# Hybrid decoder trunk on one core: untransformed residual into the transposes, the pre-norm factor applied later, sublayer ends in halves, the memory split once, four slots of split weights

## The chip, the core and the metric

The kernel runs on one core of a Trainium2 chip. The metric is the time of one execution in microseconds (us). TensorE is PE in the profile (PEld is its weight load), VectorE is DVE, ScalarE is ACT, GpSimd is POOL, SyncE is SP.

## The reference

Two layers of four sublayers each run on 256 tokens of width 1024. Every sublayer is `x += f * rmsnorm(Sub(rmsnorm(x, g_pre)), g_post)`, all in float32:

```python
def rmsnorm(x, g):
    xf = x.astype(jnp.float32)
    y = xf * lax.rsqrt(jnp.mean(xf * xf, -1, keepdims=True) + EPS)
    return (y * g.astype(jnp.float32)).astype(x.dtype)
def swiglu(x, wg, wu, wd):
    return (jax.nn.silu(x @ wg) * (x @ wu)) @ wd
...
    for l in range(DEPTH):
        h = rmsnorm(x, g[0])
        x = x + 0.5 * rmsnorm(swiglu(h, ffn_w_gate[l, 0], ffn_w_up[l, 0], ffn_w_down[l, 0]), g[1])
        h = rmsnorm(x, g[2])     # mixer: layer 0 MLA and mLSTM side by side, layer 1 sparse attention (DSA)
        ...
        x = x + rmsnorm(y, g[3])
        h = rmsnorm(x, g[4])
        y = memory_cross_attention(h, rmsnorm(mem, mem_norm_g[l]), xa_wq[l], xa_wk[l], xa_wv[l], xa_wo[l])
        x = x + rmsnorm(y, g[5])
        h = rmsnorm(x, g[6])
        x = x + 0.5 * rmsnorm(swiglu(h, ffn_w_gate[l, 1], ffn_w_up[l, 1], ffn_w_down[l, 1]), g[7])
```

The FFN width is 2816. The factor of the pre-norm, one number for each token, commutes with the products of `h` with a weight, since each product is linear in `h`. The cross-attention keys and values are products of the normalised memory (256 rows) with two weights for each layer.

## The kernel before, in words

The sublayers are numbered 0 to 7: FFN 0, mixer 1, cross-attention 2, FFN 3, FFN 4, mixer 5 (DSA), cross-attention 6, FFN 7. The tokens are two tiles of 128, t = 0 and 1.

**Products.** Each float32 operand of a large product is kept as two fp32r tiles, a rounded one (hi) and the rest (lo), and a product is three matmuls: hi by hi, hi by lo, lo by hi. Weights come in chunks of 128 x 2048 (1 MB): SP loads a chunk into one of two `raw` slots, ACT writes `w_hi` (`hi_half`, L1094), DVE writes `w_lo` (`lo_half`, L1616), and the raw slot is free for the load of the chunk after next. Split chunks lie in `RING` = 3 slots, and `hi_half` waits until PE has used the chunk three places before. `split_to(c)` in the code of an engine issues the splits up to chunk c, so where it stands sets that engine's order of work. Every engine has its program written out by hand and runs it in that order; semaphores link them.

**FFN.** There are 11 pairs of 256 hidden columns. A pair p is chunks G.p (gate), U.p (up) and D.p (down). PE does G.0, U.0, then for each p G.(p+1), U.(p+1), D.p, and last D.9 and D.10 by token tile (`last_downs`). ACT applies silu to the gate bank (L1158), DVE multiplies with the up bank (`gate_up`, L1686), ACT and DVE split the result (L1162, L1691).

**Sublayer end and next beginning (`boundary` on ACT, DVE; `begin` on PE).** PE finishes the output sums of tile 0, then of tile 1. For each tile ACT squares the 1024 sums (L1115), POOL makes the post-norm factor (L541, L543), DVE multiplies with the gain row (`gained`, L1648) and adds to x (`residual`, L1655). ACT squares the new x, POOL makes the pre-norm factor, DVE scales x by it into `xn` (`input_rows`, L1629), and PE transposes `xn` (`input_transposes`, L746, eight 128 x 128 pieces). ACT and DVE read the transposed input with the gains, one 128 x 128 piece at a time, into `h_hi` (L1123) and `h_lo` (L1636). Where `FILL` names one, PE has a product of the memory to do meanwhile, in two halves (`fill`): before sublayers 1, 2, 3, 4 and 6, not before 5 and 7.

**Memory.** PE transposes the normalised memory once at the start, ACT copies it to `memT`, and for each layer ACT and DVE make `m_hi` and `m_lo` of it with that layer's gains (`mem_hi`, L1197, and `mem_lo`, L1729): near the end of FFN 0, and in the middle of cross-attention 2.

**Start.** ACT squares the two tiles of x, splits G0.0, and reads the transposed input after the parameter loads have come.

Of the kernel before, what the change touches and what calls it, by code (L numbers as in the profile page):

```python
# [20 lines left out]
P = 128  # L21
# [4 lines left out]
EPS = 1e-6  # L26
# [10 lines left out]
RING = 3  # L37
# [170 lines left out]
FFNS = {0: 0, 3: 1, 4: 2, 7: 3}  # L208

# [6 lines left out]
def build(nc, A, out):  # L216
    ctx = ExitStack()
    with ctx:
# [15 lines left out]
        g_hi, g_lo = (sb(name, [P, 2, 2, TOK], F32R) for name in ("g_hi", "g_lo"))  # L234
        memT = sb("memT", [P, KT, TOK])
# [31 lines left out]
        ss = sb("ss", [P, NN, NT])  # L267
# [20 lines left out]
        sg = Vf[:, 0:1024].rearrange("p (a n) -> p a n", a=2)  # L288
        gu = Vf[:, 1024:2048].rearrange("p (a n) -> p a n", a=2)
# [11 lines left out]
        latf, latTf, xmf = flat(lat[:, :, :]), flat(latT[:, :, :]), flat(xmT[:, :, :])  # L301
        vmT = flat(V[:, 1, :, :]).rearrange("p (h n) -> p h n", h=4)
# [32 lines left out]
        norm_no = {n: i for i, n in enumerate(NORMS)}  # L335

# [7 lines left out]
        silu_done, gu_done = sem("silu_done"), sem("gu_done")  # L344
# [5 lines left out]
        y0_full = sem("y0_full")  # L350
# [8 lines left out]
        mem_full, mem_read = sem("mem_full"), sem("mem_read")  # L359
# [24 lines left out]
        assert PEEL + TURN * TURNS + 2 == PAIRS and 3 * TURN % (RING * RAWS) == 0 and 2 * TURN % BANKS == 0  # L384
# [49 lines left out]
        NP = MG + L * KT  # L434

# [81 lines left out]
        def _(pool):  # L517
# [42 lines left out]
            link(pool.memset(ones[:, :], 1.0))  # L560
# [9 lines left out]
            for s in range(SUBS):  # L570
# [1379 lines left out]
```

## Time and profile before

| | us |
|---|---|
| three runs | 1211.93, 1204.28, 1207.73 |
| median | 1207.73 |
| span of the profiled execution | 1206.9 |
| PE busy | 1123.6 (93%) |
| DVE busy, ACT busy | 645.2, 548.8 |
| first matmul starts, last one ends | 12.18, 1200.05 |

The time of the profiled execution is known as its span alone, 1206.9 us. PE is busy for 93% of it. A row of the timeline gives the start, the length and the idle time before it with its releaser. A row of the stretches gives PE's busy time and the mean of the granted clock, where 1.00 is 2.4 GHz and 0.50 is 1.2 GHz.

### The profile page before, as it was taken

The page shows a single profiled execution, that of the slowest core. Times are in us where ns is not written, and L with a number is a line of the kernel's source. Part 1 is how long each engine was busy: PE and PEld are TensorE (multiplying, and loading weights), DVE is VectorE, ACT ScalarE, POOL GpSimd, SP SyncE. Part 2 cuts the span into 40 slices and gives each one's busy share as a digit, 9 for nine tenths or more (in the row PEclk, how much of TensorE's full clock was granted, in tenths as well). Part 3 has the DMA queues.
Part 4 walks back from the last instruction along what each step waited for, and adds up shares of the span by engine and source line. Part 5 has one row for each costly group of instructions (what it writes and reads, how often), then busy time and mean ns, then how long its engine had stood idle before and what let it go on. Part 6 is the DMA issues. An engine that isn't in the chain of part 4 may idle for free.

```text
span 1206.9 us, 18323 instructions
## 1 busy us (share of the span) xinstructions
PE 1123.6 (93%) x7626; PEld 1038.3 (86%) x7626; DVE 645.2 (53%) x729; ACT 548.8 (45%) x715; POOL 54.0 (4%) x142
## 2 busy tenths in 40 slices
PE   5999999999878889999989999998978887999997
PEld 5999999997768789999989999997856776999996
DVE  4554555643866655444474445455565655544443
ACT  5544344636636654433453443345344645433432
POOL 4000000100010000000010000001100101000000
PEclk9999999999989989999999999998999998999999
DMA  8455555623233355555546555554153332655551
GB/s 266 161 192 194 186 174 174 189 87 116 103 105 127 136 183 186 191 191 174 197 135 210 178 199 180 180 178 134 42 163 105 124 136 91 207 177 184 194 179 70
DMA packets 144346, 193.05 MB, mean 160 GB/s; under 512 B 3271, under 2 KB 127117, under 8 KB 144285
## 3 DMA queue, kind: packets, MB, share of 16 engines
q1 hardware_dynamic: 143020, 187.93, 46.9%
q0 software_dynamic: 1264, 4.25, 1.0%
q8 instruction: 45, 0.74, 0.2%
q14 instruction: 17, 0.13, 0.0%
HBM read 191.12 MB, written 1.05 MB: 159 GB/s over the span
## 4 chain that ended last, share of the span: by engine, by line
PE 84%; DVE 7%; ACT 4%; DMA 2%; issue 1%; POOL 1%; SPq 0%; ACTq 0%; DVEq 0%; POOLq 0%
PE psum L713 23%; PE psum L631 16%; PE psum L632 16%; PE psum L633 16%; PE psum L839 4%; PE psum L642 2%; PE psum L644 2%; PE psum L643 2%; DVE h_lo L1636 2%; DVE w_lo L1616 1%; ACT w_hi L1094 1%; ACT V L1115 1%; PE psum L808 1%; DMA raw<-in_ab_w_out 1%; PE psum L830 1%
## 5 line engine op out<-in xcount | busy, mean ns | idle before, releaser
L1616 DVE TENSOR_TENSOR w_lo<-raw,w_hi 128x2048 fp32r<-128x2048 f32 x170 | 388.9, 2291 | 336.6 <-ACT w_hi L1094 336.4
L1094 ACT ACTIVATE w_hi<-raw 128x2048 fp32r<-128x2048 f32 x170 | 325.0, 1918 | 376.4 <-PE psum L633 217.9
L631 PE MATMUL psum<-h_hi,w_hi 128*128 128x256 f32 x1568 | 449.5, 287 | 12.2 <-DVE h_lo L1636 12.2
L632 PE MATMUL psum<-h_lo,w_hi 128*128 128x256 f32 x1568 | 448.1, 286 | 0.0
L633 PE MATMUL psum<-h_hi,w_lo 128*128 128x256 f32 x1568 | 447.9, 286 | 0.0
L631 PEld LDWEIGHTS psum<-h_hi,w_hi 128*128 128x128 f32 x1568 | 305.7, 195 | 15.7 <-issue 14.3
L632 PEld LDWEIGHTS psum<-h_lo,w_hi 128*128 128x128 f32 x1568 | 305.7, 195 | 1.7 <-issue 0.2
L633 PEld LDWEIGHTS psum<-h_hi,w_lo 128*128 128x128 f32 x1568 | 305.4, 195 | 0.0
L713 PE MATMUL psum<-w_hi,g_hi 128*128 128x512 f32 x352 | 108.9, 391 | 0.0
L713 PE MATMUL psum<-w_lo,g_hi 128*128 128x512 f32 x352 | 108.7, 390 | 0.0
L713 PE MATMUL psum<-w_hi,g_lo 128*128 128x512 f32 x352 | 108.6, 389 | 0.0
L713 PEld LDWEIGHTS psum<-w_lo,g_hi 128*128 128x128 f32 x352 | 66.1, 188 | 14.1
L713 PEld LDWEIGHTS psum<-w_hi,g_lo 128*128 128x128 f32 x352 | 66.1, 188 | 14.0
L713 PEld LDWEIGHTS psum<-w_hi,g_hi 128*128 128x128 f32 x352 | 63.5, 189 | 10.8
L1686 DVE TENSOR_TENSOR V<-V,psum 128x512 f32<-128x512 f32 x44 | 30.2, 687 | 78.7 <-PE psum L633 74.0
L541 POOL TENSOR_SCALAR ms<-ss 128x1 f32<-128x1 f32 x42 | 13.3, 316 | 1050.5 <-ACT V L1115 1049.9
L1123 ACT ACTIVATE h_hi<-psum,gcol 128x128 fp32r<-128x128 f32 x128 | 35.6, 386 | 19.1 <-PE psum L746 19.1
L642 PE MATMUL psum<-w_hi,h_hi 128*128 128x256 f32 x128 | 37.9, 296 | 5.3 <-DVE h_lo L1636 5.3
L713 PE MATMUL psum<-w_hi,h_hi 128*128 128x512 f32 x96 | 32.1, 417 | 9.1 <-DVE h_lo L1771 5.0
L1162 ACT ACTIVATE g_hi<-V 128x512 fp32r<-128x512 f32 x44 | 27.2, 617 | 27.9 <-DVE V L1686 27.9
L1158 ACT ACTIVATE V<-psum 128x512 f32<-128x512 f32 x44 | 25.6, 581 | 26.3 <-PE psum L633 26.3
L643 PE MATMUL psum<-w_lo,h_hi 128*128 128x256 f32 x128 | 37.3, 291 | 0.0
(236 smaller groups left out, 1128.7 us busy)
## 6 DMA issues: line engine op xcount, KB each, us to landing
raw<-in_ffn_w_gate SPq DMA_DIRECT2D x44, 1024.0 KB, 5.2
raw<-in_ffn_w_up SPq DMA_DIRECT2D x44, 1024.0 KB, 5.2
raw<-in_ffn_w_down SPq DMA_DIRECT2D x44, 1024.0 KB, 4.9
raw<-in_ab_w_in SPq DMA_DIRECT2D x9, 1024.0 KB, 5.3
gain_row<-in_norm_g POOLq DMA_DIRECT2D x8, 512.0 KB, 6.0
raw<-in_xa_wk SPq DMA_DIRECT2D x4, 1024.0 KB, 5.0
raw<-in_ab_w_out SPq DMA_DIRECT2D x4, 1024.0 KB, 4.8
raw<-in_xa_wq SPq DMA_DIRECT2D x4, 1024.0 KB, 5.1
```

Of the source, the lines that this page charges most:

```text
L631: nc.tensor.matmul(o, wh, a_hi[:, k, :], start=(k == 0), stop=False)
L632: nc.tensor.matmul(o, wh, a_lo[:, k, :], start=False, stop=False)
L633: last = nc.tensor.matmul(o, wl, a_hi[:, k, :], start=False, stop=(k == KT - 1))
L642: nc.tensor.matmul(o, ah, hi[:, k, :], start=(k == 0), stop=False)
L643: nc.tensor.matmul(o, ah, lo[:, k, :], start=False, stop=False)
L713: last = nc.tensor.matmul(psum[:, 2 * t + half, :], a, w[:, k, 512 * half:512 * (half + 1)], start=(first and k == 0 and a is ah and w is hi),
L839: last = nc.tensor.matmul(out_[0:rows, cols], a, b, start=(n == 0), stop=(n == len(terms) - 1))
L1094: nc.scalar.activation(w_hi[:, c % RING, 0:k * n], raw[:, c % RAWS, 0:k * n], ACT.Copy)\
L1123: ins = nc.scalar.activation(h_hi[:, k, P * t:P * (t + 1)], y[:, t, P * k:P * (k + 1)], ACT.Copy, scale=gain(s, k))
L1162: nc.scalar.activation(g_hi[:, p % 2].rearrange("p a n -> p (a n)"), gu[:, p % 2, :], ACT.Copy)\
L1616: nc.vector.tensor_tensor(w_lo[:, c % RING, 0:k * n], raw[:, c % RAWS, 0:k * n], w_hi[:, c % RING, 0:k * n].bitcast(F32), ALU.subtract).th ...
L1686: nc.vector.tensor_tensor(gu[:, p % 2, :], sg[:, p % 2, :], bank(f"U{s}.{p}"), ALU.mult)\
```

## The change

The residual x itself is transposed for every sublayer but mixer 1 (`RAW_INPUT`). The pre-norm factor of the token goes elsewhere. In an FFN one matmul of a diagonal tile with ones (L833 of the new kernel) gives the factors as a row for all partitions, ACT copies it to `rbc`, and DVE multiplies each gate bank with it (`gate_scale`) ahead of silu; the factor of the up half is undone by the post-norm, whose epsilon is changed for it (`eps_in`). In a cross-attention it becomes the scale of the exponential, and in mixer 5 the indexer's key is scaled. Squares and `gained` work on halves of 512 columns. The down products go half by half, the transposes of tile 0 stand ahead of the last group of six matmuls of tile 1, and the rest of the boundary on ACT and DVE is written in a new order. The memory is split once without gains, and the gains go into the eight memory weight chunks (xk, xv), whose split becomes 8 + 8 instructions of 128 x 256. `RING` is 4, for which `g_hi` and `g_lo` share space with `xcT` and `ogT`.

```diff
-RING = 3
+RING = 4
+RAW_INPUT = (0, 2, 3, 4, 5, 6, 7)
# PE
-            def last_downs(t, pair, first=False, ready=None):
...
+            def last_downs_1(pair, s, first=False):
+                for half in range(2):
+                    for n, (c, a_hi, a_lo) in enumerate(pair):
+                        final = n == len(pair) - 1
+                        if half and final and s + 1 in RAW_INPUT:
+                            input_transposes(s + 1, 0)
+                        last = down_half(c, 1, half, a_hi, a_lo, first and n == 0, final)
...
             def input_transposes(s, t):
-                pe.wait_ge(xn_done[t], s + 2 if s else 1)
+                if s not in RAW_INPUT:
+                    pe.wait_ge(xn_done[t], 2)
+                elif s:
+                    pe.wait_ge(x_done[t], s)
...
                 feature_major(f"U{s}.0", h_hi, h_lo)
+                for t in range(NT):
+                    pe.wait_ge(rdiag_done, NT * FFNS[s] + t + 1)
+                nc.tensor.matmul(psum[:, 0, 0:TOK], ones[:, :], rdiag, start=True, stop=True).then_inc(rbc_full, 1)
                 if s == 0:
+                    pe.wait_ge(rbc_done, 1)
# ACT, boundary
+                else:
+                    if fill:
+                        split_to(last + 2)
+                    square_half(1, 0)
+                    input_hi(s + 1, 0, [0])
+                    square_half(1, 1)
+                    input_hi(s + 1, 0, [1])
+                    square(f"pre{s + 1}", 0, x[:, 0, :])
+                    input_hi(s + 1, 1)
                     split_to(last + 2 + fill)
+                    square(f"pre{s + 1}", 1, x[:, 1, :])
# ACT, ffn
                 split_to(c0 + 1)
+                act.wait_ge(rbc_full, FFNS[s] + 1)
+                nc.scalar.activation(rbc, psum[:, 0, 0:TOK], ACT.Copy).then_inc(rbc_done, 1)
+                if s == 0:
+                    mem_hi()
                 for p in range(PEEL):
                     triple(p)
# ACT, hi_half
+                if name[:2] in ("xk", "xv"):
+                    for j in range(KT):
+                        o = slice(n * j, n * (j + 1))
+                        ins = nc.scalar.activation(w_hi[:, c % RING, o], raw[:, c % RAWS, o], ACT.Copy,
+                                                   scale=mem_gain(name, j))
# DVE, boundary
+                else:
+                    if fill:
+                        split_to(last + 2)
+                    gained(s, 1, [0])
+                    input_lo(s + 1, 0, [0])
+                    gained(s, 1, [1])
+                    residual(s, 1)
+                    input_lo(s + 1, 0, [1])
+                    input_lo(s + 1, 1)
                     split_to(last + 2 + fill)
+                    if s + 1 in FFNS:
+                        row_scale(s + 1)
# DVE, ffn
+                def gate_scale(p, i=0):
+                    dve.wait_ge(*later(full(f"G{s}.{p}"), 2 * TURN // BANKS, i))
+                    nc.vector.tensor_tensor(gs[:, p % 2, :].rearrange("p (a n) -> p a n", a=2),
+                                            bank(f"G{s}.{p}").rearrange("p (a n) -> p a n", a=2),
+                                            rbc.unsqueeze(1).to_broadcast([P, 2, TOK]), ALU.mult)\
+                        .then_inc(scaled_done, 1)
...
                 def triple(p, i=0):
                     c = c0 + 2 + 3 * p
+                    gate_scale(p, i)
...
+                dve.wait_ge(rbc_done, FFNS[s] + 1)
                 for p in range(PEEL):
                     triple(p)
```

**Place 1, ACT at the beginning of FFN 3** (`h_hi` is the input, the two `w_hi` of before are chunks U3.0 and G3.1, and V takes the silu). Before:

```order
L1123 ACTIVATE h_hi<-psum,gcol 128x128 [waits turned1]
L1123 ACTIVATE h_hi<-psum,gcol 128x128 x3
L1094 ACTIVATE w_hi<-raw 128x2048 [waits down_done,raw_full1]
L1094 ACTIVATE w_hi<-raw 128x2048 [waits bank_full1,raw_full0]
L1158 ACT_TABLE_LOAD
L1158 ACTIVATE V<-psum 128x512 [waits bank_full2]
```

The same place of the change, where `lat` holds the row of factors (`rbc`):

```order
L1202 ACTIVATE h_hi<-psum,gcol 128x128 x3
L1172 ACTIVATE w_hi<-raw 128x2048 [waits down_done,raw_full1]
L1194 ACTIVATE V,ss<-x_state 128x1024 [waits square_done1]
L1185 ACTIVATE XK<-psum 128x512 [waits bank_full1]
L1283 ACTIVATE lat<-psum 128x256 [waits rbc_full]
L1172 ACTIVATE w_hi<-raw 128x2048 [waits down_done,raw_full0]
L1260 ACT_TABLE_LOAD
L1260 ACTIVATE V<-work 128x512 [waits scaled_done]
```

The split of G3.1 stood right behind that of U3.0; now the copy of the factors stands between them, and it waits for PE's matmul behind U3.0.

**Place 2, PE at the end of U3.0** in the change (the L671 to L673 rows are G and U products):

```order
L671 MATMUL psum<-h_hi,w_hi 128x256
L672 MATMUL psum<-h_lo,w_hi 128x256
L673 MATMUL psum<-h_hi,w_lo 128x256
L833 MATMUL psum<-lat,ones 128x256 [waits rdiag_done]
L671 MATMUL psum<-h_hi,w_hi 128x256 [waits bank_read0,split_lo]
```

The last row is the first matmul of G3.1, and `split_lo` is DVE's half of that chunk's split. Before, no matmul stood between U3.0 and G3.1.

**Place 3, ACT at the start of the program.** Before, with the split of G0.0 ahead of the input:

```order
L1115 ACTIVATE V,ss<-x_state 128x1024 [waits x_load0]
L1115 ACTIVATE V,ss<-x_state 128x1024 [waits x_load1]
L1094 ACTIVATE w_hi<-raw 128x2048 [waits raw_full0]
L1271 ACTIVATE gcol<-psum 128x128 [waits bank_full0]
L1107 ACTIVATE pcol<-psum 128x54 [waits bank_full0]
L1123 ACTIVATE h_hi<-psum,gcol 128x128 [waits turned0,bank_read0]
```

The change:

```order
L1368 ACTIVATE gcol<-psum 128x128 [waits bank_full0]
L1185 ACTIVATE pcol<-psum 128x54 [waits bank_full0]
L1202 ACTIVATE h_hi<-psum,gcol 128x128 [waits turned0,bank_read0]
L1202 ACTIVATE h_hi<-psum,gcol 128x128 x3
L1202 ACTIVATE h_hi<-psum,gcol 128x128 [waits turned0]
L1202 ACTIVATE h_hi<-psum,gcol 128x128 x3
L1172 ACTIVATE w_hi<-raw 128x2048 [waits raw_full0]
L1202 ACTIVATE h_hi<-psum,gcol 128x128 [waits turned1]
```

The split of G0.0 has moved from ahead of the parameters to between the two token tiles of the input; the sine of the positions stays ahead of the copy of the factors.

## Rows read from the trace of the kernel before

**Rows 1.** The page: busy us (share of the span) and instructions of each engine.

```profile
PE 1123.6 (93%) x7626; PEld 1038.3 (86%) x7626; DVE 645.2 (53%) x729; ACT 548.8 (45%) x715; POOL 54.0 (4%) x142
```

**Rows 2.** The chain of waits inside FFN 3: start, us, what.

```profile
573.36 5.47 PE psum L713 x24
590.34 5.47 PE psum L713 x24
```

**Rows 3.** PE by stretches behind boundaries: us, busy (matmuls), clock, DMA share, GB/s.

```profile
208.50:224.50 16.00, 14.16 (x117) 1.00 0.45 140
358.20:374.20 16.00, 12.93 (x95) 0.89 0.30 102
417.80:433.80 16.00, 12.93 (x88) 0.81 0.30 103
...
817.50:833.50 16.00, 11.24 (x64) 0.68 0.31 100
946.10:962.10 16.00, 12.43 (x93) 0.89 0.33 115
1001.30:1017.30 16.00, 8.75 (x51) 0.68 0.14 41
sum 112.00, PE 85.37; mean PE 12.20
```

**Rows 4.** A stretch of PE at the beginning of FFN 7, same columns.

```profile
1011.70:1014.70 3.00, 3.00 (x14) 0.50 0.00 0
```

**Rows 5.** Timeline of the boundary from sublayer 3 to 4.

```profile
608.68 1.91 ACT L1094 ACTIVATE w_hi<-raw 128x2048 fp32r<-128x2048 f32 x1
629.00 0.37 PE L631 MATMUL psum<-h_hi,w_hi 128*128 128x256 f32 x1 [2.10 <-DVE h_lo L1636]
628.52 3.76 ACT L1094 ACTIVATE w_hi<-raw 128x2048 fp32r<-128x2048 f32 x2
```

**Rows 6.** Groups by line: count, busy us, mean ns, idle before.

```profile
L1616 DVE TENSOR_TENSOR w_lo<-raw,w_hi 128x2048 fp32r<-128x2048 f32 x170 | 388.9, 2291 | 336.6 <-ACT w_hi L1094 336.4
L713 PE MATMUL psum<-w_hi,g_hi 128*128 128x512 f32 x352 | 108.9, 391 | 0.0
L713 PEld LDWEIGHTS psum<-w_hi,g_hi 128*128 128x128 f32 x352 | 63.5, 189 | 10.8
L543 POOL TENSOR_TENSOR rstd<-ms,minus_half 128x1 f32<-128x1 f32 x42 | 23.3, 555 | 3.5
```

**Rows 7.** Timeline of cross-attention 2: the memory's split in eight pieces.

```profile
402.55 3.30 ACT L1197 ACTIVATE m_hi<-memT,pcol 128x256 fp32r<-128x256 f32 x8
405.88 3.26 DVE L1729 SCALAR_TENSOR_TENSOR m_lo<-memT,pcol,m_hi 128x256 fp32r<-128x256 f32 x8 [2.30 <-ACT m_hi L1197]
```

**Rows 8.** Timeline of other boundaries and of the last tile.

```profile
1011.61 0.55 PE L631 MATMUL psum<-h_hi,w_hi 128*128 128x256 f32 x1 [1.63 <-DVE h_lo L1636]
830.54 0.38 PE L642 MATMUL psum<-w_hi,h_hi 128*128 128x256 f32 x1
1200.09 1.02 ACT L1115 ACTIVATE V<-psum 128x1024 f32<-128x1024 f32 x1 [4.33 <-PE psum L713]
```

**Rows 9.** Groups by line and form, same columns as rows 6.

```profile
L1655 DVE SCALAR_TENSOR_TENSOR x_state<-KTs,rstd,x_state 128x1024 f32<-128x1024 f32 x16 | 20.6, 1285 | 0.6
L839 PE MATMUL psum<-krT,ogT 128*128 128x256 f32 x32 | 7.1, 381 | 1.7 <-ACT krT L1107 1.7
```

**Rows 10.** Timeline of the start, and PE's 16 transposes of the memory in the chain.

```profile
14.05 4.24 ACT L1123 ACTIVATE h_hi<-psum,gcol 128x128 fp32r<-128x128 f32 x16 [0.72 <-PE psum L746]
18.64 0.55 PE L631 MATMUL psum<-h_hi,w_hi 128*128 128x256 f32 x1 [2.13 <-DVE h_lo L1636]
29.43 2.33 DVE L1616 TENSOR_TENSOR w_lo<-raw,w_hi 128x2048 fp32r<-128x2048 f32 x1 [1.36 <-ACT w_hi L1094]
34.02 0.20 DVE L1822 TENSOR_SCALAR ang<-ang 128x64 f32<-128x64 f32 x1
31.70 1.75 PE psum L773 x16
```

More of the change, by code:

```diff
@@ L266, in build @@
         NN = len(NORMS)
-        ss = sb("ss", [P, NN, NT])
+        ss = sb("ss", [P, NN, NT, 2])
+        part = sb("part", [P, NN, NT])
+        eps_in = sb("eps_in", [P, SUBS, NT])
         ms = sb("ms", [P, NN, NT])
@@ L711, in down_tile @@
                     for a, w in ((ah, hi), (ah, lo), (al, hi)):
-                        for half in range(2):
-                            last = nc.tensor.matmul(
-                                psum[:, 2 * t + half, :], a, w[:, k, 512 * half:512 * (half + 1)],
-                                start=(first and k == 0 and a is ah and w is hi),
-                                stop=(final and k == 1 and a is al))
+                        last = nc.tensor.matmul(
+                            psum[:, 2 * t + half, :], a, w[:, k, 512 * half:512 * (half + 1)],
+                            start=(first and k == 0 and a is ah and w is hi),
+                            stop=(final and k == 1 and a is al))
+                return last
+            def down_tile(c, t, a_hi, a_lo, first, final, i=0):
+                for half in range(2):
+                    last = down_half(c, t, half, a_hi, a_lo, first, final, i)
                 return last
@@ L788, in ffn @@
                 act_ready(p - 1)
-                for t in range(NT):
-                    last_downs(t, pair, ready=lambda: act_ready(p))
+                last_downs_0(pair, ready=lambda: act_ready(p))
+                last_downs_1(pair, s)
             def down_rows(name, i, first=False):
@@ L1263, in cross @@
                 boundary(s, C[f"xo{l}.1"])
-            for t in range(NT):
-                act.wait_ge(x_load[t], 16)
-                square("pre0", t, x[:, t, :])
-            split_to(0)
             act.wait_ge(*full("gains"))
@@ L1274, in _ @@
             input_hi(0, 0)
+            split_to(0)
             input_hi(0, 1)
+            split_to(1)
+            for t in range(NT):
+                act.wait_ge(x_load[t], 16)
+                square("pre0", t, x[:, t, :])
             split_to(2)
@@ L1615, in lo_half @@
                 dve.wait_ge(split_hi, n_split[c] + 3 * TURN * i)
+                name = chunks[c][0]
+                if name[:2] in ("xk", "xv"):
+                    for j in range(KT):
+                        o = slice(n * j, n * (j + 1))
+                        ins = nc.vector.scalar_tensor_tensor(w_lo[:, c % RING, o], raw[:, c % RAWS, o],
+                                                             mem_gain(name, j), w_hi[:, c % RING, o].bitcast(F32),
+                                                             ALU.mult, ALU.subtract)
+                    ins.then_inc(split_lo, 1)
+                    return
                 nc.vector.tensor_tensor(w_lo[:, c % RING, 0:k * n], raw[:, c % RAWS, 0:k * n],
@@ L1662, in boundary @@
                 residual(s, 0)
[L1663 removed]
+                if s + 1 == SUBS:
+                    gained(s, 1)
+                    residual(s, 1)
+                elif s + 1 not in RAW_INPUT:
                     input_rows(s + 1, 0)
[L1665 to L1669 removed]
+                    gained(s, 1)
+                    residual(s, 1)
```

270 lines of the change are left out of this document (165 added, 105 removed).

## The prediction

> **What bounds the kernel.** The page first: of a span of 1206.9 us PE is busy 1123.6, DVE 645.2, ACT 548.8 [rows 1]. Then the chain of waits: inside an FFN its down rows return every 16.98 us (590.34 - 573.36) and take 5.47 [rows 2], so the 96 matmuls of 256 columns take the other 11.51, 0.120 each. PE never waits there; ACT and DVE have slack. Less work on them inside an FFN is worth nothing, and more costs nothing until some wait of PE is touched. The idle time lies between sublayers. In seven stretches of 16 us, each from the last down matmul of a sublayer, PE is busy 85.37 of 112 us, so 26.6 are idle [rows 3], the one left out reading like that from 358.20. The clock column gives the second price: 16 x 2 x (1 - mean) us of each stretch run at 1.2 GHz, that is 0, 3.5, 6.1, 3.5, 10.2, 3.5 and 10.2 us. There 14 matmuls take 3.00 us [rows 4], 0.214 each for 0.120, so a microsecond of matmuls at that level loses 0.44. Taking off what of it is idle anyway, about 13 us are lost: boundaries cost 40 us in all. Outside them are the first matmul at 12.18 and the end.
>
> **Ends in halves, raw transposes (boundary 3 to 4, the pattern).** I rebuild it from the rows. Today the down products of tile 0 start at 607.32 (590.34 + 16.98), one chunk's half for one tile is six matmuls, 1.37 us (5.47/4), tile 0 ends at 612.8, and the first G matmul is at 629.00 [rows 5], followed by 3.5 us at the low clock, 1.5 lost: 630.5 in effect. Changed: ACT splits the memory chunk from 608.68 [rows 5] in eight pieces. They take 3.30 on ACT and 3.26 on DVE [rows 7] where one takes 1.91 and 2.29, and the lo pieces wait for all of hi, so DVE is free at 615.3. Two halves of `gained` (0.7 each) and the residual (1.29 [rows 9]) make x of tile 0 at 618.0. PE wants it after three of four down halves of tile 1, at 616.9: it waits 1.1. Transposes 0.85, last six matmuls: end 620.2. The second half then needs a square (0.7), POOL (0.9, of it 0.56 the power [rows 6]) and the residual, 3.0 us, but DVE has G4.0's lo half (2.29), two `gained` halves and four h_lo (1.1) in a row behind 618.0 and finishes at 624.1; PE is busy with half the fill (2.88) and waits 1.0. Then 0.85, and 2.88 of fill under which h_hi and h_lo are made: G4.0 at 627.8. Gain 2.7 us. The low clock is left out, since the first boundary idles 1.84 us in pieces (16 - 14.16) and keeps 1.00 [rows 3].
>
> **The others, in the same way.** 1 to 2: the memory chunk is split long before tile 0 ends, no first wait, second 0.2: gain 4.6, of them 1.5 clock. 2 to 3: gain 5.5 (2.7 clock), in which I have netted cross-attention 2: `m_hi` and `m_lo` go (3.3 and 3.3 us [rows 7]), but the two pieced splits, xv0.1 and xk1.0, delay the softmax of the third unit and PE by 1.8; together +0.6. 5 to 6: the pieced split of xv1.0 starts at tile 0's own end, x of tile 0 is late and PE waits 2.8 before the transposes and 1.1 later; the first product comes when it does now, and the clock loss moves and is longer: cost 0.6. 6 to 7, without a fill: PE waits 3.1 and 1.9 instead of 7.3, G7.0 at 1007.8 instead of 1011.61 [rows 8], but the low clock then lies on matmuls: gain 3.1. End: the square that ends last is 512 wide instead of 1.02 us [rows 8], and `gained` too: gain 0.8. 0 to 1 (not raw, but pieced): x of tile 0 comes 1.5 later, the chain of tile 1 follows it, 0.9 of delay, and one wait of 2.4 in place of 1.84 in pieces, with a likely clock drop: cost 2.2. 4 to 5, without a fill: c.1's hi split stood ahead of the second input tile and now stands behind it on ACT, hence c.0 earlier but c.1's first product at 831.0 for 830.54 [rows 8] after an idle of 6 us, low clock behind it: cost 2.7.
> Gains 16.7, costs 5.5.
>
> **The factor row in FFN 3, 4 and 7.** This decides. Place 1 of the change shows that G.1's split, which ran under G.0 and U.0 (628.52, two chunks in a row [rows 5]), now stands on ACT behind the copy of the factors, and place 2 that these come from a matmul behind U.0. So when U.0 ends PE does that matmul (0.38 long, 0.3 by spacing [rows 9]), and waits for the copy (128 x 256, 3.30/8 = 0.4 [rows 7]), the hi split 1.9 [rows 5] and the lo split 2.29 [rows 6]: 4.6 us idle. Nothing covers it, as PE's next instruction is G.1. With the matmul, 4.9. The nearest rows for the clock behind it: 3.07 us of idle, 2.10 of it in one piece [rows 3, 5], gave 3.5 us at 1.2 GHz (1.5 lost), the 7.3 of 6 to 7 gave 10.2 [rows 3], of which up to 4.5 would be lost on matmuls. I take 2.0, nearer the first, since the wait is a single one. 6.9 each, 20.7 for three. No second stall: the raw slot of G.1 frees at that moment, D.0's load, splits included, needs about 9.5 us, and PE has G.1 and U.1 (11.5).
>
> **FFN 0.** The split of G0.0 (1.9, lo 2.29) now stands between the two input tiles (place 3). h_hi of tile 0 takes 14.05 to 16.2 [rows 10], the split to 18.1, its lo to 20.4, four h_lo 1.1: first G at 21.4 for 18.64. The lo splits that free the next two raw slots end later (20.4 and 24.7), so the lo split that ended at 31.76 and the angle chain behind it, 34.22 [rows 10], end 3.1 later, at 37.35; the sine and then the copy of the factors wait for it on ACT, and PE, with U.0 done at 34.5, waits for the copy until 38.1 (3.2 idle) before the memory transposes. They end at 39.85 for 33.45: 6.4, and 1.9 for the clock. Cost 8.3.
>
> **Costs at nothing.** `gate_scale` (a 128x512 product, about 0.7 on DVE) 44 times: DVE has 8 us free per pair; it leads silu by 5.8 us. Its cover is U.p; without it each pair would pay 0.7. The extra `eps_in` and part sums on POOL lie behind what is waited for. The fourth slot removes waits of ACT for PE of which PE saw none. Half-major down order: matmuls of L713 have 352 weight loads for 352 matmuls [rows 6], so the pair of halves never shared a load, and back-to-back accumulation in one bank (the 0.120 above) is no slower per column than alternating banks (5.47/24 = 0.228 for 512). The Trainium skill (TensorE: Matmul & The Clock Gate, What a matmul computes) says that weights can be loaded once and kept for repeated matmuls. By that, the old order would load half as often and the new one would add 12 loads of 0.19 per down chunk if exposed, some 2.3 us, over 100 us for 56 chunks; by the row it adds none.
>
> **Sum.** -16.7 + 5.5 + 20.7 + 8.3 = +17.8, so 1206.9 becomes 1224.7. The median of the runs is 0.8 above this execution: **1225.5 us**, 1.5% slower.
>
> **Rivals.** (1) *The clock does not pay for the new waits* (idle counts, 1.2 GHz does not follow). For it: 1.84 us of idle left 1.00 [rows 3]. Against: 3.07 already brought it down. Costs are then 3 x 4.9 + 6.4 + 0.9 + 0.5 - 1.3 (5 to 6 loses its clock price) = 21.2, gains 16.7 + 2.2 (6 to 7): +2.3, 1210. (2) *Faster: the boundaries pay in full.* Mechanism: with the transposes of tile 0 under the last downs and both splits early, no boundary idles nor leaves 2.4 GHz, the price being the 40 us of rows 3 plus 0.8. Against the bare new waits (14.7 + 6.4) that is -19.7, 1188. It decides from the point where boundaries return more than the new costs, some 22 of 40 without clock loss, 34 with it; my rebuilding finds 16. Against it: x of tile 1 needs 3 us of ACT, POOL and DVE whatever the order, and 4 to 5 and 6 to 7 have no fill. (3) *The low clock lasts 10.2 us after every new wait*, as after the largest idle today: 4.0 in place of 2.0 each time, and more at 0 to 1, 4 to 5 and 5 to 6: about 12 to 14 more, 1238. (4) *The half-major order is slower.* The price 0.02 us for each of some 1340 down matmuls, 27 us, 1252; rows against it as said.
> By the Trainium skill (TensorE: Matmul & The Clock Gate, Why this matters for your kernels) idle gaps between bursts of matmuls bring the lower clock back; the trace agrees, mean 0.68 behind the largest.
>
> **Numbers.** Forecast 0.55, (1) 0.25, (2) 0.08, (3) 0.10, (4) 0.02. Within 1% of the median, 1195.7 to 1219.8, is about what a measurement of this kernel can't tell from no change. Of the forecast, whose own terms leave about +-8, four fifths lie above 1219.8 (0.44); with (3) and (4), and 0.02 of (1) with the clock held in part, slower is 0.58. Faster is 0.09, from (2) and errors in the boundaries; same has the remaining 0.33, from (1) and the low side of the forecast. The range 1208 to 1237 holds the forecast, most of (1) and nearly half of (3).
>
> **What would show it.** In FFN 3, 4 and 7 one PE wait of about 4.6 us on DVE's w_lo behind the factor matmul, none before. In FFN 0 a first G matmul near 21.4, and a wait of some 3 us ahead of the memory transposes, on ACT. G4.0 starts 20.5 us behind the first down matmul of FFN 3's last pair, now 21.7; PE's wait before c.1 about 6. The 16.98 us of a pair unchanged. It is wrong if G.1's wait is short, if the boundary stretches keep 1.00 throughout and idle under 1 us, or if a pair takes longer than 16.98.

## The result, and the profile after

The changed kernel takes **1235.46 us** (median of four runs, 1234.13 to 1238.33) beside 1209.53 for the kernel before on the same chip: ratio 1.0217, 95% interval 1.0195 to 1.0238. It is slower, by 25.9 us where 17.8 were forecast. The profiled execution spans 1234.7 us for 1206.9, 27.8 more. The page of the changed kernel, beside rows 1 of before:

```profile
PE 1135.8 (92%) x7634; PEld 1042.9 (84%) x7634; DVE 672.5 (54%) x829; ACT 562.3 (46%) x794; POOL 75.0 (6%) x168
```

PE is busy for 12.2 us more, with only eight matmuls more. The chain of waits in FFN 3 says where half of this is (start, us, what; L754 are the down matmuls, which were L713; of before in [rows 2]):

```profile
568.08 5.61 PE psum L754 x24
585.20 5.62 PE psum L754 x24
```

A pair now takes 17.12 us for 16.98. The products of G and U are as they were; the 24 down products take 5.61 for 5.47. In 44 pairs this is 6.2 us that the forecast did not have.

The seven boundary stretches, cut at the last down matmul as in [rows 3] (columns: us, busy (matmuls), clock, DMA share, GB/s):

```profile
219.80:235.80 16.00, 14.04 (x116) 1.00 0.53 169
370.40:386.40 16.00, 15.63 (x132) 1.00 0.48 161
427.90:443.90 16.00, 15.62 (x132) 1.00 0.50 160
632.50:648.50 16.00, 15.48 (x130) 1.00 0.49 154
836.30:852.30 16.00, 7.66 (x42) 0.78 0.07 14
971.40:987.40 16.00, 15.46 (x130) 1.00 0.48 165
1023.80:1039.80 16.00, 11.16 (x64) 0.68 0.25 83
sum 112.00, PE 95.05; mean PE 13.58
```

The four boundaries with a fill and a raw input (370.40, 427.90, 632.50, 971.40) work as the change says: under 0.6 us idle, clock 1.00. These stretches begin behind the last down matmul, though, and the wait for x of tile 0 now stands ahead of it: 0.70 us at 3 to 4 and 2.68 at 5 to 6. The two without a fill don't work so: behind 836.30 (4 to 5) PE is busy for 7.66 of 16 us where it was 11.24, and 6 to 7 has 11.16 for 8.75, but still a clock of 0.68. The timeline shows the new waits (in brackets the idle time before a row and its releaser); its first four rows are FFN 3's beginning, the others FFN 4's, the boundary 4 to 5 and FFN 7's (L671 and L682 are products of the input, L810 below are transposes of x):

```profile
447.14 0.39 ACT L1283 ACTIVATE lat<-psum 128x256 f32<-128x256 f32 x1 [9.76 <-PE psum L833]
447.43 1.90 ACT L1172 ACTIVATE w_hi<-raw 128x2048 fp32r<-128x2048 f32 x1
449.36 2.29 DVE L1723 TENSOR_TENSOR w_lo<-raw,w_hi 128x2048 fp32r<-128x2048 f32 x1 [1.10 <-ACT w_hi L1172]
451.71 0.58 PE L671 MATMUL psum<-h_hi,w_hi 128*128 128x256 f32 x1 [4.60 <-DVE w_lo L1723]
...
656.36 0.58 PE L671 MATMUL psum<-h_hi,w_hi 128*128 128x256 f32 x1 [4.60 <-DVE w_lo L1723]
...
850.13 0.55 PE L682 MATMUL psum<-w_hi,h_hi 128*128 128x256 f32 x1 [5.63 <-DVE w_lo L1723]
...
1049.87 0.55 PE L671 MATMUL psum<-h_hi,w_hi 128*128 128x256 f32 x1 [4.60 <-DVE w_lo L1723]
```

Read downwards: copy of the factors, hi split, lo split, and only then PE goes on. At the start of the program (beside [rows 10]):

```profile
21.74 0.55 PE L671 MATMUL psum<-h_hi,w_hi 128*128 128x256 f32 x1 [5.46 <-DVE h_lo L1743]
38.98 0.31 ACT L1384 ACTIVATE ang<-ang 128x128 f32<-128x128 f32 x1 [5.55 <-DVE ang L1958]
39.20 0.37 ACT L1283 ACTIVATE lat<-psum 128x256 f32<-128x256 f32 x1
39.62 3.60 PE L841 MATMUL psum<-ident,KTs 128*128 128x128 f32 x16 [3.85 <-ACT lat L1283]
```

The copy stands behind the sine, as forecast, and the 16 transposes of the memory take 3.60 us for 1.75: the granted clock over 39.60 to 43.20 is 0.53, and 1.00 over 31.70 to 33.45 of before.

Where the 27.8 us are: the time between the first and the last down matmuls of the sublayers, worked out from the traces of four kernels. `e2` and `e10` are experiments below; a stage in which two kernels are alike still differs by up to 2.1 us between them (mixer 5, `e10` and the kernel `e7` that it is built on) and once by 2.8 (mixer 5's downs, the change and `e5`).

| stage | before | change | e2 | e10 |
|---|---|---|---|---|
| start to first down of FFN 0 | 44.81 | 54.56 | 54.22 | 46.19 |
| downs of FFN 0 | 163.89 | 165.48 | 165.48 | 163.95 |
| 0 to 1, mixer 1 | 116.46 | 116.69 | 115.55 | 116.69 |
| downs of mixer 1 | 33.04 | 33.70 | 33.90 | 33.92 |
| 1 to 2, cross-attention 2 | 42.66 | 41.03 | 39.84 | 40.07 |
| its downs | 16.94 | 16.48 | 16.52 | 16.52 |
| 2 to 3 | 36.54 | 37.26 | 31.57 | 31.58 |
| downs of FFN 3 | 163.89 | 167.26 | 167.26 | 164.78 |
| 3 to 4 | 35.38 | 37.48 | 31.16 | 33.08 |
| downs of FFN 4 | 163.89 | 166.36 | 166.35 | 164.78 |
| 4 to 5, mixer 5 | 94.32 | 97.23 | 97.02 | 87.36 |
| its downs | 34.28 | 37.88 | 39.37 | 35.74 |
| 5 to 6, cross-attention 6 | 39.60 | 34.38 | 34.24 | 36.31 |
| its downs | 15.58 | 17.99 | 16.56 | 16.50 |
| 6 to 7 | 34.90 | 39.23 | 34.14 | 30.97 |
| downs of FFN 7 | 163.89 | 165.48 | 165.48 | 163.90 |
| end | 6.85 | 6.24 | 6.23 | 6.24 |

### The profile page after: what moved, and what is told of

The parts are those of the page before. It is cut to its first block, busy times and chain, and to the rows that moved or that the text cites. A ratio compares the mean times of both kernels' runs of the same rounds, so it can differ in the third digit from the quotient of the medians.

```text
span 1234.7 us, 18613 instructions
## 1 busy us (share of the span) xinstructions
PE 1135.8 (92%) x7634; PEld 1042.9 (84%) x7634; DVE 672.5 (54%) x829; ACT 562.3 (46%) x794; POOL 75.0 (6%) x168
## 4 chain that ended last, share of the span: by engine, by line
PE 80%; DVE 8%; ACT 6%; DMA 2%; issue 2%; POOL 1%; SPq 0%; POOLq 0%; DVEq 0%; ACTq 0%
PE psum L754 22%; PE psum L671 15%; PE psum L673 15%; PE psum L672 15%; PE psum L907 4%; DVE w_lo L1723 2%; ACT w_hi L1172 2%; PE psum L682 2%; PE psum L684 2%; PE psum L683 2%; DVE x_state L1765 1%; ACT w_hi L1168 1%; PE psum L810 1%; DVE w_lo L1718 1%; PE psum L898 1%
## 5 line engine op out<-in xcount | busy, mean ns | idle before, releaser
L1723 DVE TENSOR_TENSOR w_lo<-raw,w_hi 128x2048 fp32r<-128x2048 f32 x162 | 371.1, 2291 | 204.5 <-ACT w_hi L1172 204.2
L671 PE MATMUL psum<-h_hi,w_hi 128*128 128x256 f32 x1568 | 449.4, 287 | 20.9 <-DVE w_lo L1723 13.8
L673 PE MATMUL psum<-h_hi,w_lo 128*128 128x256 f32 x1568 | 447.6, 285 | 0.0
L671 PEld LDWEIGHTS psum<-h_hi,w_hi 128*128 128x128 f32 x1568 | 305.4, 195 | 24.6 <-DVE w_lo L1723 15.0
L673 PEld LDWEIGHTS psum<-h_hi,w_lo 128*128 128x128 f32 x1568 | 305.2, 195 | 0.0
L754 PE MATMUL psum<-w_hi,g_both 128*128 128x512 f32 x704 | 228.6, 396 | 0.0
L754 PEld LDWEIGHTS psum<-w_hi,g_both 128*128 128x128 f32 x704 | 132.7, 189 | 30.2
L754 PE MATMUL psum<-w_lo,g_both 128*128 128x512 f32 x352 | 139.6, 396 | 0.0
L1812 DVE TENSOR_TENSOR work<-psum,lat 128x512 f32<-128x512 f32 x44 | 30.4, 691 | 145.5 <-PE psum L673 118.5
L754 PEld LDWEIGHTS psum<-w_lo,g_both 128*128 128x128 f32 x352 | 66.3, 188 | 14.2
L1264 ACT ACTIVATE g_both<-V 128x512 fp32r<-128x512 f32 x44 | 27.8, 632 | 78.1 <-DVE V L1820 78.1
L1743 DVE SCALAR_TENSOR_TENSOR h_lo<-psum,gcol,h_hi 128x128 fp32r<-128x128 f32 x128 | 35.2, 344 | 28.5 <-ACT h_hi L1202 28.3
L754 PE MATMUL psum<-w_hi,h_hi 128*128 128x512 f32 x96 | 40.7, 424 | 8.2 <-DVE h_lo L1909 4.1
L682 PE MATMUL psum<-w_hi,h_hi 128*128 128x256 f32 x128 | 38.0, 297 | 10.3 <-DVE w_lo L1723 5.6
L1260 ACT ACTIVATE V<-work 128x512 f32<-128x512 f32 x44 | 27.3, 620 | 40.9 <-DVE work L1812 40.8
L754 PE MATMUL psum<-w_lo,h_hi 128*128 128x512 f32 x96 | 38.6, 403 | 0.0
```

The costliest lines, as they stand in the source:

```text
L671: nc.tensor.matmul(o, wh, a_hi[:, k, :], start=(k == 0), stop=False)
L673: last = nc.tensor.matmul(o, wl, a_hi[:, k, :], start=False, stop=(k == KT - 1))
L682: nc.tensor.matmul(o, ah, hi[:, k, :], start=(k == 0), stop=False)
L754: last = nc.tensor.matmul(psum[:, 2 * t + half, :], a, w[:, k, 512 * half:512 * (half + 1)], start=(first and k == 0 and a is ah and w is hi),
L1723: nc.vector.tensor_tensor(w_lo[:, c % RING, 0:k * n], raw[:, c % RAWS, 0:k * n], w_hi[:, c % RING, 0:k * n].bitcast(F32), ALU.subtract).th ...
L1743: ins = nc.vector.scalar_tensor_tensor(h_lo[o], y[:, t, P * k:P * (k + 1)], gain(s, k), h_hi[o].bitcast(F32), ALU.mult, ALU.subtract)
```

## Experiments

The theory was the forecast's: new waits for G.1's split and their clock (20.7), FFN 0's start (8.3), boundaries that return 11.2 net. Open was what lengthens the pair.

### Is it the order of the halves?

My first theory for the longer pair was that it is. `e1_down_order` goes back to the old order in all down products but the last chunks:

```diff
 def down_tile(c, t, a_hi, a_lo, first, final, i=0):
-    for half in range(2):
-        last = down_half(c, t, half, ...)
...
+    for k in range(2):
+        ...
+        for a, w in ((ah, hi), (ah, lo), (al, hi)):
+            for half in range(2):
+                last = nc.tensor.matmul(psum[:, 2 * t + half, :], a, w[:, k, ...], ...)
```

> The changed kernel with the loop's down products, and the first chunk of each last pair, back in the old order: each pair of halves one behind the other. The half-major order stays only in the last chunks of a sublayer. Theory (the half-major order costs PE time): the down row of an FFN pair goes from 5.61 back to 5.47 us and the pair from 17.12 to 16.98; 44 chunks in the FFNs and 10 or so in the mixers and cross-attentions at 0.14 each give 6 to 7.5 us, so 1235.5 becomes 1228 to 1229.5. Rival (the longer pair comes from something else that the change brought, such as the g_both tile, the ring of four or DVE's additional product): the row stays 5.61, the pair 17.12, and the time 1235 to 1236.

`b1_before_half_major` puts `for half in range(2):` outermost in `down_tile` of the kernel before.

> The kernel before with one edit: in every down product the halves are the outer loop, so that six matmuls in a row accumulate in one bank. Theory (the order by itself costs 0.14 us per chunk): the FFN down row goes from 5.47 to 5.61 us, the pair from 16.98 to 17.12; 56 chunks give 7.8 us, 1209.5 becomes 1217 to 1217.5. The forecast's view (the order is free): 1209 to 1210, row 5.47.

The first took 1236.43 us (1.0232, 1.0200 to 1.0263), the second 1207.59 (0.9992, 0.9975 to 1.0008). The chain of each, the first kernel first:

```profile
567.54 5.61 PE psum L767 x24
584.66 5.61 PE psum L767 x24
```

```profile
573.09 5.47 PE psum L713 x24
590.07 5.47 PE psum L713 x24
```

Both contradict me: the old order keeps 5.61, the new one keeps 5.47 in the kernel before. My theory fell, the forecast's sentence that the order is free stands, and rival (4) is dead.

### The address of the stationary tiles

The down products have one more thing that the change moved: `g_hi` and `g_lo`, their stationary operands, now lie at `shared_at`, behind `vaug`. `e5_aligned` moves that block from byte 211680 of a partition to 203392, `b2_before_g_shifted` shifts `g_hi` and `g_lo` of the kernel before from 123008 to 123040. What lies behind them there moves by 64; the weight slots lie ahead and stay.

```diff
 # e5_aligned
-(behind vaug)  shared = sb("shared", [P, 2, 4, TOK]); g_both = ...
+(ahead of xmT) shared = sb("shared", [P, 2, 4, TOK]); g_both = ...
 # b2_before_g_shifted
+        pad0 = sb("pad0", [P, 8])
         g_hi, g_lo = (sb(name, [P, 2, 2, TOK], F32R) for name in ("g_hi", "g_lo"))
+        pad1 = sb("pad1", [P, 8])
```

> The changed kernel with the block that holds g_hi and g_lo allocated ahead of xmT instead of behind vaug: its address in a partition is 203392, a multiple of 64 bytes, in place of 211680, which is 32 more than one. Nothing else moves. Theory (new, since neither the order of the halves nor a wait explains the longer pair): the down products read their stationary tiles from g_hi and g_lo, and from the address of the changed kernel each of the 24 takes some 6 ns longer. The down row then goes from 5.61 to 5.47 us, the pair from 17.12 to 16.98, and 44 chunks give 6.2 us: 1235.5 becomes 1229 to 1229.5. Rival (DVE's additional product and the shifted reads and writes beside the down products slow them): the row stays 5.61, time 1235 to 1236.

> The kernel before with one edit: 32 bytes of a partition are left free ahead of g_hi and 32 behind g_lo, so that these two stand at 123040 in place of 123008, and all that follows is shifted by 64 bytes. Theory (the address of the stationary tiles costs 6 ns per down matmul of an FFN): row 5.47 becomes 5.61 us, pair 16.98 becomes 17.12, 44 chunks give 6.2 us, 1208.6 becomes 1214.5 to 1215. Rival (the address is free, the change's other parts cost it): row 5.47, 1208 to 1209.

Measured: 1231.89 us (1.0194, 1.0158 to 1.0230) and 1215.09 us (1.0056, 1.0034 to 1.0077). The chains:

```profile
566.67 5.47 PE psum L754 x24
583.65 5.47 PE psum L754 x24
```

```profile
559.87 5.59 PE psum L715 x24
576.96 5.59 PE psum L715 x24
```

Both rows went where the address theory put them, in opposite directions, and the shift of 32 bytes made the kernel before 0.56% slower. In `e5_aligned` the downs of FFN 0 and 7 take 163.89 us again; those of 3 and 4 take 165.99 and 164.79 (167.26 and 166.36 in the change), since the transposes of the next sublayer's tile 0 and the wait ahead of them stand among them. That is 6.0 less in four. Its median gave back 3.6 where 6 to 6.5 were expected. The traces show why it is less: this execution has 3.4 us at 1.2 GHz in the boundary 0 to 1 and 3.4 in mixer 5's downs that the change's doesn't have, and these two stages are 1.2 and 2.8 us longer. Why it has them is not shown. Fine were 123008 and 203392, slow 123040 and 211680. The first two are multiples of 128, the others lie 32 above a multiple of 64, so the runs don't tell whether a multiple of 64 is enough. The mean of a matmul grew (390 to 396 ns); the weight loads kept their 189 ns, so why the address matters stays open. The Trainium skill (SBUF — State Buffer, Operand start alignment) asks only that an operand starts at a multiple of its element size, which is a rule of what is allowed and not of speed; both slow addresses obey it.

### The factor row: idle time and clock taken apart

`e2_early_g1` splits G.1's chunk ahead of the copy:

```diff
 # ACT, ffn
-split_to(c0 + 1)
+split_to(c0 + 2)
 act.wait_ge(rbc_full, FFNS[s] + 1)
 # DVE, ffn
-split_to(c0 + 1)
+split_to(c0 + 2)
```

> The changed kernel with the split of G.1's chunk ahead of the factor row's copy on ACT, and ahead of the wait for it on DVE, in FFN 3, 4 and 7 (in FFN 0 it already was). Theory (the forecast's term of 6.9 us each): the waits of 4.60 us on w_lo go and with them the 3.4 to 6.8 us at 1.2 GHz behind them, worth about 2.0; nothing new waits, as the copy of 0.4 us is only needed by DVE's product of G.0. Three times 6.6: 1235.5 becomes 1215 to 1216. Rival 1 (the clock doesn't pay for these waits): only 3 x 4.6, 1221.5 to 1222. Rival 2 (the first down product then waits, since the product, silu, gate and act of pair 0 come one behind the other on two engines that also split three chunks): a wait of 1 to 4 us ahead of the first down product of FFN 3, 4 and 7, and 1219 to 1228.

1217.06 us (1.0074, 1.0049 to 1.0098), 18.4 less than the change, a little short of the 19.5 to 20.5 expected; without a clock's part it would have been at most 13.8. By the table the three stages with the waits are 5.7, 6.3 and 5.1 us shorter, 17.1 in sum. The three waits are gone, and smaller ones come one chunk later:

```profile
451.22 0.39 PE L671 MATMUL psum<-h_hi,w_hi 128*128 128x256 f32 x1 [0.80 <-DVE w_lo L1723]
...
649.64 0.39 PE L671 MATMUL psum<-h_hi,w_hi 128*128 128x256 f32 x1 [0.24 <-DVE w_lo L1723]
...
1037.32 0.39 PE L671 MATMUL psum<-h_hi,w_hi 128*128 128x256 f32 x1 [0.80 <-DVE w_lo L1723]
```

`e8_filler_g1` leaves the wait and takes away only its idleness (the new helper is written out here):

```diff
 nc.tensor.matmul(psum[:, 0, 0:TOK], ones[:, :], rdiag, ...).then_inc(rbc_full, 1)
+if s:
+    for i in range(30):
+        nc.tensor.matmul(psum[:, 1, 0:TOK], m_hi[:, i % KT, 0:P], m_hi[:, i % KT, :], start=True, stop=True)
```

> The changed kernel with 30 matmuls of 128 x 256 (of m_hi with itself, into a bank of y that nothing reads) behind the factor row's matmul in FFN 3, 4 and 7. They take 3.6 us and change nothing that is waited for: G.1 still waits for its w_lo, and PE is idle for 1.0 instead of 4.6 us. What can change is the clock alone. Theory (my term: 2.0 us of each of these waits is lost to 1.2 GHz behind it): the granted clock stays at 1.00 behind the three waits, where it now shows 6.8, 6.8 and 3.4 us at 0.50, and the time falls by 1.5 to 3 each, 4.5 to 8 in all: 1235.5 becomes 1227.5 to 1231. Rival 1 (the clock doesn't pay for them): 1235 to 1236. Rival 2 (the fillers take the memory's ports from ACT and DVE and the split takes longer): above 1236.

1229.81 us (1.0176, 1.0155 to 1.0198): 5.7 less than the change by the medians, 5.0 by the ratios, for work that nothing uses. By its trace the three stages are 1.9, 2.0 and 1.6 us shorter, 5.4 in sum, while G.1 still starts behind its w_lo, after 1.01 us of idling in place of 4.60. Ten microseconds from the factor matmul on, of the change, and then of this kernel:

```profile
447.10:457.10 10.00, 5.40 (x30) 0.66 0.32 108
651.70:661.70 10.00, 5.40 (x29) 0.66 0.41 129
1045.20:1055.20 10.00, 5.40 (x33) 0.83 0.33 110
```

```profile
443.90:453.90 10.00, 8.98 (x73) 1.00 0.20 71
646.40:656.40 10.00, 8.98 (x73) 1.00 0.21 61
1037.50:1047.50 10.00, 8.98 (x73) 1.00 0.28 86
```

In the change a mean of 0.66 over 10 us is 6.8 us at 1.2 GHz, 0.83 is 3.4; here the clock stays at 2.4 GHz behind all three. So each wait costs 4.6 us of idling and on average 1.7 to 1.9 of clock; my term had 4.6 and 2.0. Rivals (1) and (3) are settled: the clock does pay, and not for 10 us. The Trainium skill (TensorE: Matmul & The Clock Gate, Why this matters for your kernels) advises against idle gaps between bursts; the rows agree, and show that matmuls without a purpose fill such a gap as well as others.

### FFN 0's start

`e3_start`:

```diff
 # ACT
+split_to(0)
 act.wait_ge(*full("gains"))
 ...
 input_hi(0, 0)
 split_to(0)
 ...
-(ahead of ffn(0))       act.wait_ge(sin_args, 1); nc.scalar.activation(..., ACT.Sin)
+(in ffn, behind mem_hi) act.wait_ge(sin_args, 1); nc.scalar.activation(..., ACT.Sin)
 # DVE
+split_to(0)
 dve.wait_ge(*freed["gains"])
```

> The changed kernel with two moves in FFN 0: the split of G0.0's chunk goes back ahead of the input on ACT and DVE, and the sine goes behind the evacuation of the memory on ACT, so that the copy of the factor row waits for no angle. Theory (the forecast's term of 8.3 us, of which the measured part ahead of FFN 0's first down product is 9.75): the first G matmul comes at 18.6 to 19 instead of 21.74, the wait ahead of the memory transposes shrinks from 3.85 to about 1, these take 1.8 instead of 3.6 us, and the first down product starts at 46 to 47.5 instead of 54.56: 1235.5 becomes 1227.5 to 1229. Rival (the loads, not the order of the splits, set the pace of U.0 and G.1): the first G comes earlier, but PE then waits for a w_lo of U0.0 or G0.1, and the first down product starts at 50 or later: 1231 to 1233.

1227.60 us (1.0151, 1.0121 to 1.0180), 7.9 less, and the first down product at 46.05. The timeline:

```profile
18.83 0.36 PE L671 MATMUL psum<-h_hi,w_hi 128*128 128x256 f32 x1 [2.14 <-DVE h_lo L1744]
31.84 1.94 PE L841 MATMUL psum<-ident,KTs 128*128 128x128 f32 x16 [0.82 <-DVE KTs L1737]
```

Order, not loads, cost FFN 0 its time.

### The memory's split in pieces

`e6_plain_memory` splits these chunks in one instruction per engine (`if name[:2] in ("xk", "xv")` becomes `if False` on both). It leaves out the gain of the memory's norm, so it is a measurement and no kernel to use.

> The changed kernel with the memory chunks split in one instruction on each engine, without the memory norms' gain (this leaves out that gain: keys and values of the memory are made from rows without it). Theory (the forecast's: eight pieces take 3.3 us on each engine where one takes 1.9 and 2.3, and x of tile 0 waits for them at 3 to 4 and 5 to 6, the softmax in cross-attention 2): the wait of 1.92 before the values of the third unit in cross-attention 2 goes, the waits ahead of the first transposes of 3 to 4 (0.70) and of the co sublayer's end (2.68) fall by 1 to 2.4 us, and less of 1.2 GHz follows; 4 to 8 us in all, 1235.5 becomes 1227.5 to 1231.5. Rival (PE waits there for x of tile 0 whatever the split takes, since the chain square, POOL, residual is the longer one): under 2 us, 1234 to 1235.5.

1229.84 us (1.0185, 1.0153 to 1.0217), 5.6 less, as expected (4 to 8). In cross-attention 2 the wait of 1.92 is gone, and the stage takes 37.76 us for 41.03. The wait of 2.68 ahead of the end of mixer 5 (change, then this kernel):

```profile
968.91 1.09 PE L810 MATMUL psum<-ident,x_state 128*128 128x128 f32 x8 [2.68 <-DVE x_state L1765]
```

```profile
962.07 1.09 PE L810 MATMUL psum<-ident,x_state 128*128 128x128 f32 x8 [0.31 <-DVE x_state L1765]
```

So the pieces do hold back x of tile 0: folding the gain into the memory's weights takes 6.6 us of ACT's and DVE's work out of cross-attention 2, and its pieces cost about 5.6 of the kernel's time, clock included.

### All mended, and two ideas on top

`e7_all` joins `e2`, `e3` and `e5` and adds `if s + 1 in MIXERS: split_to(last + 2)` ahead of the second input tile at the raw boundaries, on ACT and DVE.

> The changed kernel with four things mended together: G.1's split ahead of the factor row's copy, FFN 0's start (G0.0's split first, the sine behind the memory), g_hi and g_lo at a multiple of 64 bytes, and at 4 to 5 c.1's split ahead of the second input tile (behind the square of tile 0 on ACT, ahead of input_lo of tile 1 on DVE). If they add up: 18.4 (measured for the first), 7.9 (for the second), 6.2 and 3 to 4 for c.1 (its wait of 5.63 falls to 1.5 to 2.5): 1235.5 becomes 1199 to 1200.5, 0.7 to 0.8% under the kernel before. If c.1's early split only delays the second tile (the wait moves ahead of c.0's second tile): 1202 to 1204. If the address is not the cause of the longer pair: 6 more in either case, and then no faster than the kernel before by more than 0.5%.

1195.41 us (0.9902, 0.9870 to 0.9935), 4 less than the sum. The surplus lies at c.1: 4 to 5 with mixer 5 takes 89.46 us instead of 97.23, 7.8 less where 3 to 4 were expected. The wait of 5.63 is gone altogether, and of the 10.2 us at 1.2 GHz around it (841.7 to 855.4 of the change) 3.4 are left, behind 815.7; what stays of the waits are 0.68 and 2.04 ahead of c.0's two tiles.

`e9_transposes_after` moves the transposes of tile 0 behind the last six downs, and ACT and DVE take the second half of tile 1's squares and of its `gained` ahead of tile 0's input (PE's part):

```diff
-if half and final and s + 1 in RAW_INPUT:
-    input_transposes(s + 1, 0)
 last = down_half(c, 1, half, ...)
 ...
+if s + 1 in RAW_INPUT:
+    input_transposes(s + 1, 0)
```

> The mended kernel (1195.4) with the transposes of tile 0 behind the last six down matmuls instead of ahead of them, at the six raw boundaries; ACT and DVE take the second half of tile 1 ahead of tile 0's input accordingly. The forecast held that the transposes are well placed under the downs. Theory 1 (they are in the way): the last square of tile 1 waits for the last six matmuls, which start 0.85 us, and at 3 to 4 and 5 to 6 also 0.98 and 2.65 us of waiting, later than they could. Behind the change x of tile 1 comes earlier by that, and the two boundaries without a fill (4 to 5, 6 to 7) are 0.9 to 1.5 us shorter each, 5 to 6 by up to 2: 1191 to 1193. Theory 2 (tile 0's input being late costs what tile 1 gains, since ACT and DVE take it behind the second half): 1195 to 1198.

1196.07 us (0.9886, 0.9868 to 0.9904): no difference. At 6 to 7 the wait for x of tile 1 is 3.29 for 3.24. By this kernel's timeline, POOL has the factor of tile 1 at 991.2, but DVE stands in the four h_lo of tile 0, from 991.19, and comes to the residual at 992.24. So the order on DVE took back what PE's gave; residual first was not tried.

`e10_late_memory` adds to `e7_all` (abridged; the fillers are matmuls of `m_hi` with itself, as in `e8`):

```diff
 # boundary, ACT and DVE, s in (3, 5): memory chunk behind tile 0's squares / residual
-split_to(last + 1)
 square_half(0, 0); square_half(0, 1)       # DVE: gained(s, 0); residual(s, 0)
-split_to(last + 2)
+split_to(last + 1)
 ...
+split_to(last + 2)                         # ahead of the second input tile
 # PE, 6 to 7
+filler(bank of G7.0, 24)
 input_transposes(7, 1)
+filler(bank of G7.0, 11)
```

> The mended kernel (1195.4) with two additions. At 3 to 4 and 5 to 6 the memory chunk's split in eight pieces goes behind the squares of tile 0 on ACT and behind its residual on DVE, and the chunk after it behind the square of the first input tile. At 6 to 7 PE does 24 matmuls of 128 x 256 ahead of the wait for x of tile 1 and 11 behind its transposes, into the bank that G7.0 takes next. Expected: the waits ahead of tile 0's transposes, now 0.98 and 2.65, fall to under 0.3, in their place PE waits up to 1.5 for the fill's w_lo, and the two stretches return 0.5 and 1 to 2 us; at 6 to 7 the 6.8 us at 1.2 GHz go, which returns 2 to 3 us and no idle time. Together 3.5 to 5.5: 1190 to 1192. If the clock isn't what 6 to 7 loses: 1193 to 1194. If the late memory split moves the wait only: 1195 less the clock's part.

**1191.72 us** (0.9856, 0.9836 to 0.9877), 1.4% faster than the kernel before and within the 1190 to 1192 expected. Sixteen microseconds behind the last down matmul of 6 to 7, of `e7_all` and of this kernel:

```profile
990.30:1006.30 16.00, 11.13 (x75) 0.79 0.26 79
```

```profile
987.50:1003.50 16.00, 14.89 (x123) 1.00 0.29 87
```

6 to 7 is 1.7 us shorter (2 to 3 expected) and 5 to 6, with mixer 5's downs, 1.5 (1 to 2). At 3 to 4 nothing came back: the wait of 0.98 ahead of the transposes is gone, but two others stand in its place,

```profile
614.79 0.36 PE L675 MATMUL psum<-m_hi,w_hi 128*128 128x256 f32 x1 [1.09 <-DVE w_lo L1734]
```

and 0.53 ahead of the first G matmul, so that with FFN 3's downs it takes 0.7 us more than in `e7_all` where 0.5 less was expected. These three make 2.5 us. Another 2.1 of the difference of the traces lies in 4 to 5 with mixer 5, which the edit left as it was: the waits there are 0.68 and 2.06 us as in `e7_all` (0.68 and 2.04), but 3.4 us at 1.2 GHz follow them there and none here. So part of this hit is luck.

`e11_more_filler` puts 16 and 28 such matmuls ahead of the two waits at the end of mixer 1.

> The kernel of 1191.7 with fillers at one more place, the end of the first mixer, where PE waits 2.72 us for the transposes of the heads and 4.03 for the last down products and then runs at 1.2 GHz for 10.2 us: 16 and 28 matmuls of 128 x 256 into the bank that the next sublayer takes, ahead of the two waits. If what the other fillers showed holds here (idle that PE fills by itself keeps 2.4 GHz), the stretch at 0.50 goes, and the 5.5 us of down products and what follows them in it come back by 2.5 to 4: 1188 to 1189. If the low clock there lies mostly on time that PE waits through anyway: 1190.5 to 1191.7.

1191.69 us (0.9869, 0.9849 to 0.9890), so nothing is gained. The time lies in the second range expected, but its reason, that the low clock lies on time waited through anyway, isn't shown: that stage did get shorter (downs 31.47 for 33.92, clock 1.00 over 338 to 354 where `e10` had 0.68), but others of this execution, which the edit didn't touch, were 3.1 us longer. Whether it is worth 2 us stays open.

## Why the prediction was right in sign and short in size

- **Factor row, FFN 3, 4 and 7: 20.7 forecast.** Three waits of 4.60, to the hundredth, on the w_lo that was named. With 5.0 to 5.7 of clock and 0.9 for the matmul: 19.7 to 20.4. The stages of `e2` say 19.8 (17.1, 1.8 of small waits that stayed, 0.9). Right.
- **FFN 0: 8.3 forecast, 9.75 measured** at its first down product. First G at 21.74 (21.4), wait of 3.85 (3.2). The transposes at the low clock alone lost 1.85, about all that I had allowed for the clock (1.9), and behind 21.74 the products run at 1.2 GHz for 4.2 us; before, 14 of them take the 2.99 us behind 18.64, which is as slow. Right in its parts, 1.45 short.
- **The pair: nothing forecast, 6.2 measured. This step failed.** "The 16.98 us of a pair unchanged" rested on the instructions alone. I weighed their order, which is free, and did not weigh `shared_at`, the address of their stationary tiles, which the full diff shows. It is three quarters of the 8.1 us that the forecast lacks, and "a pair takes longer than 16.98" was one of its own signs of being wrong.
- **Boundaries: -11.2 forecast** (-16.7 and 5.5). In `e2`, less the start, the pair, its factor matmuls and its three small waits: 7.99 - 9.41 - 6.36 - 0.9 - 1.84, so -10.5; in the change itself, with the factor row at 19.7 to 20.4, -8.0 to -8.7 (27.8 - 9.75 - 6.36 less that row). Near in sum, not in parts, so part of the agreement is luck. The boundary that was rebuilt row by row came out: 3 to 4 returns about 3.0 (2.7), and G4.0 starts 20.4 us behind the first down matmul of the last pairs (20.5), though x of tile 0 and 1 are waited for 0.70 and 0.52 us, not 1.1 and 1.0. 4 to 5 costs 3.6 (2.7). The stages from 1 to 3 return 8.4 for 10.1, although the wait in cross-attention 2 is 1.92 for 1.8. 6 to 7 returns about 0.9 for 3.1: its two waits are as forecast (3.24 and 1.63 for 3.1 and 1.9), but the low clock lay on more of the matmuls. 0 to 1 costs nothing where I had 2.2, as its waits of 1.60 and 0.36 brought no clock drop in this execution; in `e5`'s a wait of 1.94 there did, 3.4 us.
- **Half-major order, gate_scale, POOL's extra work, the fourth slot: nothing forecast**, and with the address mended the pair is 16.98 with all four in place. Right. The sentence of the Trainium skill that I set against the order (TensorE: Matmul & The Clock Gate) stands under Step-by-step: what each phase is for, not under the section that I named; in the records of both kernels each matmul has a weight load of its own, and 24 matmuls take 5.47 us in either order.

Rival (2) had a true core: with the waits gone, boundaries and all, the kernel is faster (1191.7), though not the 1188 in which they cost nothing.

## What to carry to other kernels

When a step starts to wait for something new, list what stands behind it on the same engine: here a copy of 0.4 us cost 4.6, since a split of 4.2 stood behind it that nothing forced to be there. Compare the addresses of operands as well as the instructions when a tile is moved to save room. Where a wait can't be removed, matmuls into a free bank can keep the clock for what follows it: they did at the three waits of `e8` and at 6 to 7 of `e10`, while at the end of mixer 1 a gain in the median is not shown.

## What the runs showed of the hardware

- A stationary tile at 123040 or 211680 in a partition, instead of 123008 or 203392, made each down matmul of 128 x 512 5 to 6 ns longer (5.59 and 5.61 for 5.47 us per 24): 0.56% of the kernel before for a shift of 32 bytes.
- Three single waits of 4.60 us brought 6.8, 6.8 and 3.4 us at 1.2 GHz; the same waits with 3.6 us of matmuls in them that nothing uses brought none.
- The same waits don't always bring the same low clock: 4.60 us at FFN 4's beginning brought 6.8 us in the change and 3.4 in `e5`; 0.68 and 2.04 us at 4 to 5 brought 3.4 in `e7`, and 0.68 and 2.06 none in `e10`.
- Alternating two banks or staying six matmuls in one: 5.47 us per 24 either way in the kernel before, 5.61 either way in the change.
